# Two experts with fixed places, an earlier first norm, squares taken as values become final, and all w_mod batches ahead of the expert weights, in a one-core decoder trunk

## The chip, the cores and the metric

The kernel runs on one core of one Trainium2 chip. Its time is the device time of one execution in microseconds; the median of three runs is quoted. Everything is computed in float32 (the counting matmuls of the router use bfloat16, which holds their whole numbers exactly).

## The reference, cut to what matters

Two layers, 512 prompt tokens and 32 sample tokens (8 sequences of 4), width 1024.

```python
for i in range(2):
    mod = silu(c) @ w_mod[i] + b_mod[i]            # w_mod[i]: 1024 x 6144, 24 MB
    sh1, sc1, g1, sh2, sc2, g2 = split(mod, 6)
    h = rmsnorm(x, norm_g[i, 0]) * (1 + sc1) + sh1
    mix = pool_mixer(h) if i == 0 else recurrent_block(h)
    x = x + g1 * mix
    h2 = rmsnorm(x, norm_g[i, 1]) * (1 + sc2) + sh2
    x = x + g2 * moe(h2)     # 16 experts of 6 MB; best group of 4, then top 2 in it
y = rmsnorm(x, final_g)
```

`pool_mixer` takes running means over 2, 4, 8 and 16 tokens in four channel groups and multiplies each group by a 256 x 256 matrix. In `moe` each token goes to two experts; an expert is a gate, an up and a down matrix of 1024 x 512.

## The kernel before, in words

**Layout.** x and h are kept transposed: 128 partitions by 8 chunks by 544 tokens (`xT`, `hT`). Stages are separated by `stage_end`, a barrier of TensorE, ScalarE, VectorE and GpSimd over one semaphore; SyncE, which only issues loads, doesn't take part in it.

**Weights.** SyncE issues all large loads in one order, written out in `load_mod`, `load_moe` and `load_lru`. A piece is 1 MB. w_mod is 48 pieces (six batches of 8, batches 0 to 2 for layer 0, 3 to 5 for layer 1) that go round a ring of 12: the load of piece u waits until TensorE has used piece u - 12 (`mod_used`, raised in `mod`). After w_mod come 96 pieces of expert weights per layer, in 18 places: the ring of 12, two in `hT`, four in `work`. A place is loaded again when its last use is over (`wait_used`).

**Routing.** The experts are ranked by their token counts. Position 0 is the fullest. `GROUP_CAPS` says how many places of 32 tokens each position has (44 in all, 11 tiles of 4 places); tokens beyond it would go to overflow tiles, which run only where there are any. SyncE reads the ranking (`order`, ready with `order_ready`) before it loads an expert. Of a tile with one expert in all four places `spans` makes 128-wide matmuls, of any other four 32-wide ones side by side.

**A norm** is `norm`: ScalarE squares 5 chunks and VectorE 3, TensorE adds them up over the partitions (`mean`), ScalarE takes the root, VectorE the reciprocal, TensorE spreads it over the partitions, VectorE multiplies and ScalarE applies scale and shift (L1321, L1324 and L989 are the last three).

**The stages of layer 0**: TensorE transposes inputs between the parts of w_mod batch 0; norm 0; `pool_mix` (pooling on VectorE, the 256 x 256 matmuls and w_mod batches 1 to 3 on TensorE); norm 1; routing (VectorE's chain, with w_mod batches 4 and 5 put between on TensorE); the experts; the results added up. Layer 1 has norm 2, the recurrent block, norm 3, routing, experts and the last norm. In the routing of layer 1 the rows of x are also stored to DRAM through two buffers (`x_row`, L1064), for the last norm.

The functions that the change touches:

## Time and profile before

| | us |
|---|---|
| median of 3 runs (lowest, highest) | 1042.67 (1042.09, 1043.49) |
| profiled execution, its own time | 1042.29 |
| its span, first to last instruction | 1040.5 |
| TensorE busy | 867.1 (83%) |
| VectorE busy | 297.9 (29%) |
| ScalarE busy | 199.0 (19%) |
| bytes moved by DMA | 311.31 MB |
| mean granted TensorE clock | 0.912 |

The profiled execution lies within the three runs, 0.38 below their median, and 1.8 of it lie outside the span. A busy share is a mean over stages with different limits, so the rows below are read by their place in time. In a row of a timeline the first number is the start in us, the second how long the merged instructions took, and the square bracket the idle time before them with what ended it.

### The profile page before, as it was taken

To read this page: it belongs to the slowest core of one execution; us is meant where nothing else is said; L and a number is where in the kernel's file an instruction comes from. 1 tells how busy PE (TensorE), PEld (TensorE's weight loads), DVE (VectorE), ACT (ScalarE), POOL (GpSimd) and SP (SyncE) were. 2 spreads that over 40 slices of the span, in tenths; PEclk is the share of its full clock that TensorE was granted. 3 is DMA by queue.
4 is the path that set the end of the run, shared out by engine and by line. 5 is a ranking of instruction groups with operands and counts; after the bars stand their busy time and mean duration, and the time that the engine had idled before them with its cause. 6 is when DMAs were issued, how large, how long until landed. Compare 5 with 4: busy or idle time off the path is not lost.

```text
span 1040.5 us, 14093 instructions
## 1 busy us (share of the span) xinstructions
PE 867.1 (83%) x5770; PEld 446.4 (43%) x5770; DVE 297.9 (29%) x672; ACT 199.0 (19%) x355; POOL 61.8 (6%) x142
## 2 busy tenths in 40 slices
PE   2778777999999998359999999964599999999930
PEld 0433433443333332248887888743244333333210
DVE  2494470110010110363320256065110110010018
ACT  1230511000110000231111851262110000010014
POOL 1000010000011000000000000000101000011000
PEclk9989688999999999659999999967599999999975
DMA  8999989999999999592020000017999999999983
GB/s 272 413 415 422 420 323 418 422 421 420 414 420 420 420 421 375 194 389 86 1 81 1 1 1 1 6 54 277 423 421 406 331 320 408 421 420 420 422 323 145
DMA packets 58834, 311.31 MB, mean 299 GB/s; under 512 B 8173, under 2 KB 11549, under 8 KB 28041
## 3 DMA queue, kind: packets, MB, share of 16 engines
q1 hardware_dynamic: 46416, 278.98, 66.3%
q0 software_dynamic: 6336, 17.83, 4.4%
q10 hardware_dynamic: 6017, 13.58, 3.6%
q8 instruction: 47, 0.77, 0.3%
q14 instruction: 18, 0.15, 0.0%
HBM read 294.68 MB, written 21.28 MB: 304 GB/s over the span
## 4 chain that ended last, share of the span: by engine, by line
PE 69%; DMA 12%; DVE 8%; ACT 3%; issue 1%; SPq 1%; ACTq 0%; PEldq 0%; POOLq 0%; POOL 0%; PEld 0%; DVEq 0%
PE banks L666 27%; PE banks L688 13%; PE banks L862 12%; DMA ring<-in_moe_w_down_dram 5%; PE banks L915 3%; PE banks L907 3%; PE banks L884 3%; PE banks L635 2%; DMA ring<-in_w_mod_dram 2%; ACT hT L989 2%; DMA work<-h_rows,toks 2%; PE banks L589 1%; DVE work L1206 1%; DMA work<-y_rows 1%; SPq L421 1%
## 5 line engine op out<-in xcount | busy, mean ns | idle before, releaser
L666 PE MATMUL banks<-ring,work 128*32 128x512 f32 (+1 forms) x1280 | 240.3, 594 | 2.7 <-DMA hT<-in_moe_w_up_dram 2.7
L688 PE MATMUL banks<-ring,work 128*32 128x512 f32 (+1 forms) x992 | 155.6, 593 | 4.4 <-DMA ring<-in_moe_w_down_dram 4.4
L862 PE MATMUL banks<-hT,ring 128*128 128x272 f32 x512 | 120.8, 398 | 7.4 <-ACTq L365 6.6
L666 PEld LDWEIGHTS banks<-ring,work 128*32 128x32 f32 (+1 forms) x1280 | 72.4, 118 | 115.8 <-issue 113.4
L666 PE MATMUL banks<-work 128*32 128x512 f32 (+1 forms) x592 | 113.6, 594 | 0.8 <-DMA work<-in_moe_w_up_dram 0.8
L862 PEld LDWEIGHTS banks<-hT,ring 128*128 128x128 f32 x512 | 98.5, 193 | 29.3 <-ACTq L365 6.8
L666 PE MATMUL banks<-hT,work 128*32 128x512 f32 (+1 forms) x368 | 92.2, 612 | 1.7 <-DVE work L1549 1.7
L688 PEld LDWEIGHTS banks<-ring,work 128*32 128x32 f32 (+1 forms) x992 | 50.9, 118 | 94.1 <-issue 92.0
L1566 DVE COPY work<-banks 128x512 f32<-128x512 f32 x22 | 15.2, 691 | 218.7 <-PE banks L688 218.7
L553 PE MATMUL banks<-ring,work 128*32 128x512 f32 x384 | 47.9, 638 | 19.4 <-DMA ring<-in_w_mod_dram 19.4
L1558 DVE TENSOR_TENSOR work<-work,banks 128x512 f32<-128x512 f32 x22 | 15.1, 687 | 143.8 <-PE banks L666 143.8
L1088 ACT COPY work<-banks 128x256 f32<-128x256 f32 x22 | 8.2, 372 | 229.9 <-PE banks L672 229.9
L1092 ACT COPY work<-banks 128x512 f32<-128x512 f32 x22 | 12.9, 585 | 201.0 <-PE banks L688 201.0
L666 PEld LDWEIGHTS banks<-work 128*32 128x32 f32 (+1 forms) x592 | 31.9, 114 | 43.5 <-issue 42.8
L1752 POOL DMA_INDIRECT y_rows<-work,yrows x22 | 22.3, 1016 | 452.6 <-DVE work L1566 452.6
L635 PE MATMUL banks<-ident,work 128*128 128x128 f32 x176 | 26.2, 295 | 16.3 <-DMA work<-h_rows,toks 16.3
L666 PEld LDWEIGHTS banks<-hT,work 128*32 128x32 f32 (+1 forms) x368 | 25.8, 123 | 30.2 <-issue 27.2
L635 PEld LDWEIGHTS banks<-ident,work 128*128 128x128 f32 x176 | 23.1, 195 | 30.4 <-issue 30.4
L553 PEld LDWEIGHTS banks<-ring,work 128*32 128x32 f32 x384 | 11.1, 113 | 50.4 <-issue 25.7
L884 PE MATMUL banks<-work,ring 128*128 128x272 f32 x128 | 29.6, 393 | 1.0 <-issue 1.0
L915 PE MATMUL banks<-work,ring 128*128 128x272 f32 x128 | 29.9, 393 | 0.1
L907 PE MATMUL banks<-work,ring 128*128 128x272 f32 x128 | 29.6, 393 | 0.4 <-issue 0.4
(256 smaller groups left out, 837.9 us busy)
## 6 DMA issues: line engine op xcount, KB each, us to landing
ring<-in_moe_w_down_dram SPq DMA_DIRECT2D x58, 1024.0 KB, 19.0
ring<-in_w_mod_dram SPq DMA_DIRECT2D x48, 1024.0 KB, 24.1
ring<-in_moe_w_up_dram SPq DMA_DIRECT2D x40, 1024.0 KB, 15.3
ring<-in_moe_w_gate_dram SPq DMA_DIRECT2D x36, 1024.0 KB, 15.4
work<-in_moe_w_up_dram SPq DMA_DIRECT2D x18, 1024.0 KB, 22.5
hT<-in_moe_w_gate_dram SPq DMA_DIRECT2D x14, 1024.0 KB, 16.2
work<-in_moe_w_gate_dram SPq DMA_DIRECT2D x14, 1024.0 KB, 17.9
hT<-in_moe_w_up_dram SPq DMA_DIRECT2D x6, 1024.0 KB, 14.1
```

The lines of the kernel that those rows point to most:

```text
L553: last = pe.matmul(bk[j * QW:(j + 1) * QW, :], scT[:, i, :], piece[u % MRING][:, j * HALF:(j + 1) * HALF], start=(i == 0), stop=(i == SPB ...
L635: last = pe.transpose(bank[4 + c // 4][:, (c % 4) * P:(c % 4 + 1) * P], xg[b].rearrange("t (p k) -> t k p", k=DC)[:, c, :], ident[:, :])
L666: last = pe.matmul(bank[part][c0:c0 + cn, :], xe[b][:, k, c0:c0 + cn], w[:, kk, :], start=(k == 0), stop=(k == DC - 1))
L688: last = pe.matmul(bank[2 + half][c0:c0 + cn, :], hidT[b][:, k, c0:c0 + cn], w[:, kk, half * HALF:(half + 1) * HALF], start=(k == 0), stop ...
L862: last = pe.matmul(bank[2 * (i % 2) + h][:, 0:H2], w[:, k, :], hT[:, k, h * H2:(h + 1) * H2], start=(k == 0), stop=(k == DC - 1))
L884: last = pe.matmul(bank[4 * (i % 2) + 2 * which + h][:, 0:H2], wai[:, which, g, k, m * P:(m + 1) * P], xcT[:, BC * g + k, h * H2:(h + 1) * ...
L907: ins = pe.matmul(bank[m][:, 0:H2], w_out(k, m), ybT[:, k, 0:H2], start=(k == 0), stop=(k == DC - 1))
L915: last = pe.matmul(bank[m % 4][:, 0:H2], w_out(k, m), ybT[:, k, H2:T], start=(k == 0), stop=(k == DC - 1))
L989: ins = act.activation(hT[:, c, 0:S], hT[:, c, 0:S], ACT.Identity, scale=gainT[:, layer, which, c, 0:1], bias=shiftT[:, layer, which, c, 0:1])
L1558: dve.tensor_tensor(hid[b], sg[b], bank[1][:, :], ALU.mult).then_inc(q["hid_done"], 1)
L1566: dve.tensor_copy(ys[b][:, HALF:D], bank[3][:, :]).then_inc(q["ys_copied"], 1)
L1752: pool.indirect_dma_start(y_rows[l], bass.IndirectOffsetOnAxis(yrows[b][:, :], 0), ys[b], None, bounds_check=2 * T - 1, oob_is_err=False). ...
```

## The change

1. **Fixed experts.** Experts 0 and 1 always get positions 14 and 15, with three places of 32 tokens each (`FIXED`, `fixed_last`), and stand first in the row of tiles. The other 14 are ranked as before, with places 4 x 3, 3 x 5, 2 x 5 and 1. Their 12 pieces go to the ring of 12, and SyncE can issue them without `order`.
2. **First norm.** The transposes of x and the sum of squares, root and spreading of norm 0 come before w_mod batch 0; scale and shift (5 chunks on ScalarE, 3 on VectorE) follow it, with a barrier on either side. The load of x is issued ahead of w_mod. The load of the pool matrices (`pw`) stays behind the second of these barriers.
3. **Squares.** In norms 1, 2 and 3 the squares are taken chunk by chunk, or tile by tile, in the stage before, as the last sums of x become final, and the mean and root are in that stage too.
4. **w_mod.** Batch 2 moves behind the third pool group, batch 3 to the start of routing, batches 4 and 5 behind the matmuls that make the token lists. All loads of w_mod are still ahead of the experts in SyncE's order.
5. **Buffers.** `htok` and `x_row` have five buffers each in place of two, so that ScalarE waits for no store of them.

```diff
-    GROUP_CAPS = [4] * 3 + [3] * 6 + [2] * 7
-    GROUP_OF = [p for p, n in enumerate(GROUP_CAPS) for _ in range(n)]
+    FIXED = 2
+    RANKED = NE - FIXED
+    GROUP_CAPS = [4] * 3 + [3] * 5 + [2] * 5 + [1] + [3] * FIXED
+    PLACE_ORDER = [*range(RANKED, NE), *range(RANKED)]
+    GROUP_OF = [p for p in PLACE_ORDER for _ in range(GROUP_CAPS[p])]
...
+    SQ_BY_ACT = (SQ_ACT, DC, NPT, 2 * DC)
+    SQ_BY_DVE = (DC - SQ_ACT, 1, 1, 1)
+    AFFINE_ACT = 5
+    MEAN_BANK = (0, 3, 4, 4)
+    MOD_SLOT = [u % MRING for u in range(AHEAD)]
+    MOD_LAST = {MOD_SLOT[u]: u + 1 for u in range(AHEAD)}
...
-        htok = [ys[0], ys[1]]
+        htok = [work[:, n:n + D] for n in (11264, 15360, 16384, 17408)] + [ys[0]]
-        x_row = [work[:, D:2 * D], work[:, 4 * D + 3 * F:5 * D + 3 * F]]
+        x_row = [work[:, D:2 * D], work[:, 4 * D + 3 * F:5 * D + 3 * F], ys[1], work[:, 13312:13312 + D], work[:, 14336:14336 + D]]
...
+            def load_fixed(l, u):
+                p, part, h = u
+                x = SLOT[u]
+                if l == 0:
+                    sp.wait_ge(mod_used, MOD_LAST[x])
+                elif x < 2:
+                    sp.wait_ge(o_added, 2 * DC)
+                else:
+                    sp.wait_ge(lru_used, max(x // 2 + 1, 4 if x < 4 else 0))
+                load_piece(l, p - RANKED, 2 * part + h, piece[x], piece_loaded[x])
...
             def load_moe(l):
-                sp.wait_ge(rt[l]["order_ready"], l + 1)
                 expert = {}
                 for u in LOADS:
                     p, part, h = u
+                    if p >= RANKED:
+                        load_fixed(l, u)
+                        continue
+                    if not expert:
+                        sp.wait_ge(rt[l]["order_ready"], l + 1)
...
                         sp.wait_ge(rt[l]["list_ready"], 2)
+                        for b in range(2):
+                            sp.wait_ge(rt[l][f"rows_stored{b}"], 16 * ((NT + 1 - b) // 2))
                         if l == 0:
-                            sp.wait_ge(mod_done, DEPTH * NBATCH)
+                            sp.wait_ge(mod_done, AHEAD // SPB)
+                        else:
+                            sp.wait_ge(x_rows_stored[1], 16 * (NT - 3))
...
-            load_mod(0, range(0, 2))
             sp.dma_start(xtok, x_prompt[0].rearrange("(j p) d -> p j d", p=P)).then_inc(in_loaded, 16)
-            load_mod(0, range(2, NSL))
+            load_mod(range(NSL))
...
+            def mean_pool(n):
+                chunks = [2 * g + m for g in GROUP_ORDER for m in range(2)]
+                pe.wait_ge(mixed_added, 6)
+                for i, c in enumerate(chunks):
+                    pe.wait_ge(sq_ready, sum(SQ_BY_ACT[:n]) + i + 1)
+                    for q in range(CT):
+                        mean_part(n, q, c, i == 0, i == DC - 1)
+                mean_samples(n)
...
                 for n, g in enumerate(GROUP_ORDER):
-                    if n == 2:
+                    if n == 3:
                         mod(2)
...
                 mod_turn(2)
-                mod(3)
-                mod_turn(3)
+                mean_pool(1)
                 stage_end(pe, "pe")
...
                 sample_logits(l)
+                if l == 0:
+                    mod(3)
...
                         counts()
+                        if l == 0:
+                            mod_turn(3)
...
-                if l == 0:
-                    mod(4)
-                    mod_turn(4)
-                else:
+                if l == 1:
...
                 last.then_inc(r["list_out"], 1)
                 if l == 0:
+                    mod(4)
+                    mod_turn(4)
                     mod(5)
                     mod_turn(5)
...
+            mean(0)
+            pe.wait_ge(silu_c, 1)
+            mod(0)
+            pe.wait_ge(state_loaded, 16 * 3)
+            pe.wait_ge(normed, DC)
+            turn_rows(state_groups(), n)
+            mod_turn(0)
+            stage_end(pe, "pe")
...
+            norm_root(0)
             mod_rows(0)
             stage_end(act, "act")
+            for c in range(AFFINE_ACT):
+                affine(0, 0, c)
+            stage_end(act, "act")
             act.dma_start(pw, pool_w[0].rearrange("g (k p) n -> p g k n", p=P)).then_inc(poolw_loaded, 16)
...
-                own(dve.scalar_tensor_tensor(key_e, count, float(NE), iota_e[:, :], ALU.mult, ALU.subtract))
+                own(dve.scalar_tensor_tensor(key_e, count, float(NE), fixed_last[:, :], ALU.mult, ALU.subtract))
```

The order of instructions shows three places. First ScalarE at the start, from the copy of w_mod batch 0 (L975 before, L1071 after) to the load of the pool matrices (`in_pool_w_dram`), squares (into `hT` from `xT`) and scale and shift (L989, L1079). Before:

```order
L975 COPY work<-banks 128x512
L979 DMA work<-in_pool_w_dram 128x8x256
L983 ACTIVATE hT<-xT 128x544 x5
L985 ACT_TABLE_LOAD
L985 ACTIVATE work<-banks,consts 128x136
L989 ACTIVATE hT<-hT,shiftT,gainT 128x512 x8
```

and now:

```order
L1083 ACTIVATE hT<-xT 128x544 x5
L1076 ACT_TABLE_LOAD
L1076 ACTIVATE work<-banks,consts 128x136
L1071 COPY work<-banks 128x512
L1079 ACTIVATE hT<-hT,shiftT,gainT 128x512 x5
L1094 DMA work<-in_pool_w_dram 128x8x256
```

The load of the pool matrices was issued before norm 0 and is now issued behind all of it. Second, TensorE at the start of routing in layer 0: logits (L720, L796; samples L727, L803), their transpose (L729, L805), the transposes of h (L755, L833), w_mod (L553, L591). Before:

```order
L720 MATMUL banks<-hT,rw_flat 32x128 x32
L727 MATMUL banks<-rw_flat,hT 32x16 x8
L729 MATMUL banks<-ident,work 128x128
L755 MATMUL banks<-ident,hT 128x128 x24
L742 MATMUL banks<-picks,before_b 128x16
```

and now:

```order
L796 MATMUL banks<-hT,rw_flat 32x128 x32
L803 MATMUL banks<-rw_flat,hT 32x16 x8
L805 MATMUL banks<-ident,work 128x128
L591 MATMUL banks<-ring,work 32x512 x32
L833 MATMUL banks<-ident,hT 128x128 x24
```

W_mod batch 3 now stands between the logits and the first transpose of h. Third, TensorE from the end of the counts (L744, L822) to the end of routing; L787 and L864 make the token lists, L564 and L602 transpose a batch's result. Before:

```order
L744 MATMUL banks<-picks,ones_b 128x16 x5
L755 MATMUL banks<-ident,hT 128x128 x8
L755 MATMUL banks<-ident,hT 32x128 x8
L553 MATMUL banks<-ring,work 32x512 x32
L564 MATMUL banks<-ident,work 128x128 x4
L787 MATMUL banks<-work 128x42 x10
```

and now:

```order
L822 MATMUL banks<-picks,ones_b 128x16 x5
L602 MATMUL banks<-ident,work 128x128 x4
L833 MATMUL banks<-ident,hT 128x128 x8
L833 MATMUL banks<-ident,hT 32x128 x8
L864 MATMUL banks<-work 128x42 x10
L591 MATMUL banks<-ring,work 32x512 x32
```

Batch 4 stood ahead of the token lists and now stands behind them.

## Rows read from the trace of the kernel before

**Rows 1.** The page, part 2: DMA rate in 40 slices of 26 us.

```profile
GB/s 272 413 415 422 420 323 418 422 421 420 414 420 420 420 421 375 194 389 86 1 81 1 1 1 1 6 54 277 423 421 406 331 320 408 421 420 420 422 323 145
```

**Rows 2.** Windows: busy time by engine; last columns DMA share, GB/s.

```profile
130.00:144.00 14.00, 8.73 (x76) 4.39 (x80) 12.36 (x50) 3.30 (x6) 0.00 (x0) 0.76 0.64 234
```

**Rows 3.** Timeline of TensorE and SyncE's queue at w_mod batch 4.

```profile
139.58 7.17 PE L553 MATMUL banks<-ring,work 128*32 128x512 f32 x64
140.81 2.90 SPq L404 DMA_DIRECT2D ring<-in_w_mod_dram  x4
```

**Rows 4.** Timeline of TensorE, the end of layer 0's experts.

```profile
416.27 3.64 PE L688 MATMUL banks<-ring,work 128*32 128x512 f32 x32 [1.27 <-DMA ring<-in_moe_w_down_dram]
```

**Rows 5.** Timeline of TensorE: w_mod batch 0, first and fourth pool group.

```profile
38.29 1.06 PE L553 MATMUL banks<-ring,work 128*32 128x512 f32 x8 [1.22 <-DMA ring<-in_w_mod_dram]
69.47 1.98 PE L621 MATMUL banks<-work 128*128 128x512 f32 x4
89.59 1.96 PE L621 MATMUL banks<-work 128*128 128x512 f32 x4
93.91 0.64 PE L564 MATMUL banks<-ident,work 128*128 128x128 f32 x4
```

**Rows 6.** Load of the pool matrices: timeline, then time to landing.

```profile
42.93 0.39 ACTq L979 DMA_DIRECT2D work<-in_pool_w_dram  x1
work<-in_pool_w_dram ACTq DMA_DIRECT2D x1, 1024.0 KB, 26.5
```

**Rows 7.** Chain of waits: norm 0, end of w_mod batch 3, norm 1.

```profile
51.41 5.05 ACT hT L989 x7
...
103.99 1.11 PE banks L553 x8
107.76 3.89 PE banks L589 x64
112.07 1.01 DVE work L1321
```

**Rows 8.** Windows after a pause of TensorE; third column from the end: clock.

```profile
58.00:60.00 2.00, 2.00 (x12) 1.33 (x10) 1.97 (x4) 0.79 (x2) 0.00 (x0) 0.50 1.03 414
```

**Rows 9.** Timeline of VectorE in the pool stage: third group's windows.

```profile
75.42 0.27 DVE L1348 COPY work<-work 128x240 f32<-128x240 f32 x1
81.09 1.41 DVE L1375 SCALAR_TENSOR_TENSOR xT<-banks,gateT,xT 128x512 f32<-128x512 f32 x2
```

**Rows 10.** Timeline of ScalarE and TensorE in layer 0's routing.

```profile
126.90 0.27 ACT L1039 ACTIVATE work<-work 128x80 f32<-128x80 f32 x1 [0.43 <-ACT work L1045]
148.56 0.71 PE L787 MATMUL banks<-work 128*128 128x42 bf16 x10 [0.43 <-DVEq L1519]
```

**Rows 11.** Timeline of VectorE before norm 2 and before norm 3.

```profile
448.29 0.42 DVE L1206 TENSOR_TENSOR xT<-xT,small 128x256 f32<-128x256 f32 x1
453.91 1.00 DVE L1321 RECIPROCAL work<-work 128x136 f32<-128x136 f32 x1 [3.06 <-ACT work L985]
678.10 0.42 DVE L1206 TENSOR_TENSOR xT<-xT,gbT 128x256 f32<-128x256 f32 x1
683.45 1.00 DVE L1321 RECIPROCAL work<-work 128x136 f32<-128x136 f32 x1 [2.79 <-ACT work L985]
```

**Rows 12.** Timeline of VectorE, ScalarE and TensorE in layer 1's routing.

```profile
718.18 0.67 DVE L1516 TENSOR_TENSOR work<-work,row_parts 128x210 bf16<-128x210 f32 x2
722.96 1.07 ACT L1064 COPY work<-banks 128x512 f32<-128x512 f32 x2 [8.21 <-DMA x_rows<-work]
728.96 0.89 PE L787 MATMUL banks<-work 128*128 128x42 bf16 x10
```

**Rows 13.** Chain of waits: starts of tiles 2 to 4, layer 0.

```profile
196.62 0.89 PE banks L635 x8
218.58 0.89 PE banks L635 x8
241.22 0.89 PE banks L635 x8
```

More of the change, by code:

```diff
@@ L590, in mean, with mean_part, mean_samples @@
                                          start=(c == squares[0]), stop=(c == squares[-1]))
                 last.then_inc(mean_ready, 1)
+                spread_root(n)
+            LAST_OWN = S - (CT - 1) * QT
+            def mean_part(n, q, c, start, stop):
+                w = QT if q < CT - 1 else LAST_OWN
+                pe.matmul(bank[MEAN_BANK[n]][q * QW:(q + 1) * QW, 0:w], mean_w[:, :], hT[:, c, q * QT:q * QT + w],
+                          start=start, stop=stop)
+            def mean_samples(n):
+                own_cols = LAST_OWN
+                pe.wait_ge(sq_dve, sum(SQ_BY_DVE[:n]) + 1)
+                for c in range(DC):
+                    last = pe.matmul(bank[MEAN_BANK[n]][(CT - 1) * QW:CT * QW, own_cols:QT], mean_w[:, :], hT[:, c, S:T],
+                                     start=(c == 0), stop=(c == DC - 1))
+                last.then_inc(mean_ready, 1)
@@ new lines, in mean_pool, with mean_tiles @@
+            def mean_pool(n):
[6 more added lines that the diff above has]
+                mean_samples(n)
+            def mean_tiles(n, qs):
+                pe.wait_ge(sq_ready, sum(SQ_BY_ACT[:n]) + min(qs[-1] + 2, NPT))
+                for c in range(DC):
+                    for q in qs:
+                        mean_part(n, q, c, c == 0, c == DC - 1)
@@ L592, in mean, with mean_lru, spread_root @@
+            def mean_lru(n):
+                tails_out = 10
+                for c in range(DC):
+                    pe.wait_ge(sq_ready, sum(SQ_BY_ACT[:n]) + max(tails_out, min(2 * c + 3, 2 * DC)))
+                    for q in range(CT):
+                        mean_part(n, q, c, c == 0, c == DC - 1)
+                mean_samples(n)
+            def spread_root(n):
                 pe.wait_ge(rstd_ready, n + 1)
@@ L1264, in _ @@
             own(dve.tensor_scalar(row_parts[:, 1, :], row_parts[:, 1, :], quarter[:, 0:1], None, ALU.add))
+            own(dve.tensor_copy(fixed_last[:, :], iota_e[:, :]))
+            for e in range(FIXED):
+                dve.memset(fixed_last[:, e:e + 1], 1e5 * (e + 1))
             own(dve.tensor_copy(invcnt[:, :], iota_e[:, 0:16]))
@@ L1537, in moe @@
                 if l == 0:
+                    mod_out(3)
                     mod_out(4)
```

193 lines of the change are left out of this document (121 added, 72 removed).

## The prediction

> **What bounds the kernel now.** I read the rate of DMA over the span first, because a weight-bound kernel shows there whether anything is left. It stands at 413 to 422 GB/s from the second slice to the fifteenth, with one dip to 323, and is near zero in the middle of layer 1 [rows 1]. So layer 0 is one long transfer up to the end of its experts, and layer 1 is not: its recurrent block runs on TensorE, and its experts have slices of 331 and 320 GB/s, where the loads wait for free places.
>
> Next the dip. From 130 to 144 the rate is 234 GB/s [rows 2], against 421 that is 14 x (1 - 234/421) = 6.2 us lost. TensorE starts w_mod batch 4 at 139.58, and SyncE issues the last four pieces of w_mod from 140.81 [rows 3]: the ring of 12 is full until batch 4 is used. After that nothing holds the transfers up. 100 pieces of 1.049 MB and 11 tiles' gathers and scatters of 0.52 MB each way are 116 MB, at 420 GB/s 277 us; 140.81 + 277 = 418, and the last half of the last down product starts at 416.27, behind its weights [rows 4]. **Layer 0 therefore ends at a fixed distance from the moment at which TensorE finishes the first piece of batch 4.** What TensorE does earlier than that in this layer is worth nothing, unless it moves that moment.
>
> Last the chain that ended last, read for what stands ahead of batch 4 and for layer 1's serial stretches; its parts are used below.
>
> **The start of layer 0, and the pool matrices.** The transposes of x no longer stand behind four pieces of w_mod, which looks like a gain. But batch 0 still can't end before its last piece, 38.29 + 1.06 = 39.35 [rows 5]. From there to the issue of the pool matrices (42.93) it was 3.6 us; now five scale-and-shift steps of 5.05/7 = 0.72 us and one more barrier (0.7, an estimate) stand in between [rows 6, 7]: 42.93 + 3.6 + 0.7 = 47.2 at best. If x comes late or batch 0 runs cold, TensorE ends batch 0 up to 7 us later: 54. I take 49, near the lower end, since x is now first in the queue. That load took 26.5 us to land [rows 6], beside a SyncE queue that never runs dry, which is as full afterwards. It landed at 42.93 + 26.5 = 69.4, and the first pool group started at 69.47 [rows 5]: this load ended the wait, and nothing ahead of it in the stage helps. Now it lands at 49 + 26.5 = 75.5 (73.7 to 80.5).
>
> The Trainium skill (DMA: Bandwidth & Descriptors, "Anatomy of one DMA") gives 2 us plus bytes at 436 GB/s, so 4.4 us for this megabyte; the row contradicts it sixfold, and by that rule the load would be hidden, which is rival A. The same page under "Queues, rings and completion order" says that each engine takes a packet from every queue in turn, by which small packets of one queue wait for the large ones of the other each time; by that rule the 26.5 stays.
>
> **From the pool matrices to norm 1.** VectorE's additions stand ahead of its third and fourth windows, so the wait passes on. Two products of a group took 93.91 - 89.59 = 4.3 us at full clock [rows 5]; TensorE has now been idle since batch 1, and after a shorter pause it ran at half clock [rows 8], so I take 7.3 (4.3 to 8.6), and 0.7 for the addition: 83.5. Windows of the third group 81.09 - 75.42 = 5.7 [rows 9]: 89.2. Third group 4.3: 93.5. Batch 2, now here, 7.2 as batch 4 [rows 3]: 100.7. Fourth group 4.3, transposes 0.6: 105.6. The mean, 3.9 [rows 7]: 109.5. Samples, root and barrier 1 (estimate): 110.5. The second group, the fourth window and the squares (0.5 to 0.6 each) lie beside. Before, the reciprocal came at 112.07 [rows 7], late because batch 3's last piece was used only at 103.99. That wait is gone, and what is late next is this chain: a gain of only 1.6 us, with what the early squares save inside it.
>
> **From norm 1 to batch 4.** ScalarE's exponential waits for its copies of the first transposes, and those now stand behind batch 3: 7.2 us and some 0.8 for a clock that is half there, 8. VectorE's whole routing chain hangs on the exponential. 126.90 - 1.6 + 8 = 133.3, 6.4 later; the token lists go from 148.56 to 155.0 [rows 10]. Batch 4 used to fill the wait ahead of the lists; now it starts 0.6 behind them, 155.6 against 139.58 [rows 3], 16.0 later, and its first piece is cold after that wait, 1 more. Against that I set 1 us of waiting for places in the last tile of before. **Layer 0 ends 16 us later** (1 with rival A's start of norm 1, 24 with both upper bounds). The fixed experts don't help here: their places are the ring's, and free up only behind batches 4 and 5. Five buffers for h save ScalarE its waits, none of them on this path. The few new constants on VectorE lie beside the loads of the first 20 us.
>
> **Norm 2.** Last sum of x done at 448.71, reciprocal at 453.91 [rows 11]. Of the 5.2 us stay a square of the last tile, half a mean, the samples and the root, 2.9 together (estimate): 2.3 saved (0 to 4).
>
> **Layer 1.** Norm 3, likewise: 678.52 to 683.45 is 4.9, of which squares of samples, their short mean, root and barrier stay, 1.8: 3.1 saved. Then the lists. VectorE had them ready at 718.85, but TensorE made them at 728.96, behind transposes of x that waited for stores through two buffers (8.21 us in one place) [rows 12]. With five buffers ScalarE's copies take some 1.5 us each, five of them end at about 718.8: 10.1 saved. Gathers still compete with weights; no change (2 us either way). What is added: places of four 32-wide matmuls where one expert filled a tile, 22.64 - 21.96 = 0.7 us in two tiles and little in the first [rows 13], 1.5, and places held by an expert that spans two tiles, 0.6 (0 to 3). In layer 0 both lie beside the transfers. **Layer 1: -3.1 - 10.1 + 2.1 = -11.1.** The fixed experts' early loads (30 us of transfers ahead of the ranking) buy nothing: TensorE had weights when the tokens came, and the experts' stretch then follows its pace.
>
> **The sum.** 16 - 2.3 - 11.1 = +2.6. The profiled execution took 1042.29, so 1044.9, which against the shown median of 1042.67 is 1045.
>
> **The rivals.**
> A, faster: the pool matrices don't bind. For: x is free of w_mod ahead of it, the stage itself starts some 8 us sooner, and SyncE's queue may leave the load more room once the ring is full. Against: 26.5 us and a start 0.04 after the landing. Then the chain runs from batch 1, whose last piece lands 8 x 2.5 us behind 38.29, at 58, is used and turned by 60 to 61, and norm 1 comes 35 behind that, at 95: 17 earlier in place of 1.6, batch 4 0.6 late, layer 0 +1, total 1 - 2.3 - 11.1 = -12.4: 1030.
> B, no change: the same mechanism, with a warm TensorE in the first group and in batch 3 (-4) or a load issued at 47.2: total -1 to +1.5, 1043.
> C, clearly slower: x late, batch 0 cold, both at the upper bound: 1052. For it speaks that w_mod loads can then run dry twice more, ahead of batches 2 and 3.
> D, overflow: the fixed experts have room for 96 tokens, the last ranked one for 32. Counted from the reference's inputs, experts 0 and 1 get 66 and 72 in layer 0, 77 and 32 in layer 1, and the smallest of the others 28 and 31, so no tile overflows; a tile more is over 22 us of TensorE. A count of 31 against 32 leaves one token of margin: 1%.
> The turning point of A against the forecast: a sum of zero needs norm 1's reciprocal at 108, so pool matrices landing at 73.
>
> **How the numbers follow.** My forecast (1044 to 1049) 0.40, C 0.13, B 0.22, A with what lies between it and B 0.24, D 0.01. A measurement of this kernel tells 0.2% (2.1 us) from no change. Faster: A and the lower end of B, 0.26. Same: most of B and the lower edge of the forecast, 0.25. Slower 0.49. The range reaches into A on one side, to C's value on the other: 1031 to 1052; the forecast's own is 1040 to 1050.
>
> **What would show it.** First pool group at 75 or so, not before 73; norm 1's reciprocal near 110; batch 4 near 156; two further dips of the DMA rate ahead of batches 3 and 4, near 115 and 150; layer 0's last product near 432; list matmuls of layer 1 ready 10 us sooner after norm 3. Wrong it would be if the pool matrices land within 10 us, or if the loads go on while batch 4 waits.

## The result, and the profile after

| | before | after |
|---|---|---|
| median (lowest, highest) of 5 runs, us | 1043.49 (1042.09, 1045.75) | 1049.5 (1048.76, 1050.86) |
| profiled execution, its span | 1042.29, 1040.5 | 1050.07, 1048.2 |
| mean granted TensorE clock | 0.912 | 0.916 |

The ratio is 1.0056, 95% interval 1.004 to 1.0073: slower by 0.6%; the medians are 6.0 us apart. The profiled executions are 7.8 apart, their spans 7.7; what follows accounts for the 7.7.

The profile page's DMA rate in 40 slices, now 26.2 us each, answers to [rows 1]:

```profile
GB/s 270 416 414 352 305 284 410 421 421 419 421 415 421 395 419 422 219 329 285 1 81 1 0 1 1 1 215 339 373 365 313 324 320 413 419 386 420 421 307 147
```

The one dip of before (323) has become three slices: 352, 305, 284. Windows over the three gaps (last column GB/s, third from the end the granted clock), which answer to [rows 2]:

```profile
92.00:95.00 3.00, 3.00 (x26) 1.26 (x28) 2.90 (x7) 0.48 (x1) 0.00 (x0) 1.00 0.21 63
114.00:124.00 10.00, 9.66 (x85) 3.21 (x85) 2.91 (x9) 4.35 (x7) 2.09 (x3) 0.50 0.38 131
148.00:158.00 10.00, 5.70 (x34) 1.79 (x38) 6.70 (x22) 0.00 (x0) 1.58 (x3) 0.50 0.25 81
```

Each stands ahead of a batch of w_mod, batches 2, 3 and 4 in turn: the queue has filled the ring and waits until TensorE uses the next piece. The timelines around them, TensorE if not said otherwise (start, duration, then line and operation), answer to [rows 3, 5, 7 and 10]:

```profile
38.97 1.94 PE L591 MATMUL banks<-ring,work 128*32 128x512 f32 x8 [1.49 <-DMA ring<-in_w_mod_dram]
48.89 0.39 ACTq L1094 DMA_DIRECT2D work<-in_pool_w_dram  x1
75.32 3.78 PE L698 MATMUL banks<-work 128*128 128x512 f32 x4 [12.91 <-DMA work<-in_pool_w_dram]
92.86 7.07 PE L591 MATMUL banks<-ring,work 128*32 128x512 f32 x64
107.67 1.00 DVE L1444 RECIPROCAL work<-work 128x136 f32<-128x136 f32 x1 [0.31 <-POOLq L389]
118.81 9.72 PE L591 MATMUL banks<-ring,work 128*32 128x512 f32 x64
130.66 0.27 ACT L1153 ACTIVATE work<-work 128x80 f32<-128x80 f32 x1 [0.43 <-ACT work L1157]
152.30 0.86 PE L864 MATMUL banks<-work 128*128 128x42 bf16 x10 [8.47 <-DVEq L1670]
153.09 9.64 PE L591 MATMUL banks<-ring,work 128*32 128x512 f32 x64
432.69 0.63 PE L764 MATMUL banks<-work 128*32 128x512 f32 x3 [1.27 <-DMA ring<-in_moe_w_down_dram]
```

Norm 1's reciprocal comes 4.4 us sooner than before, the exponential 3.8 later, the lists 3.7 later, batch 4 13.5 later, and layer 0's last product 432.69 - 416.27 = 16.4 later. In layer 1 the last sum and the reciprocal of norms 2 and 3 [rows 11], the lists, the first tile's transposes [rows 12], and the copies that end the last three tiles:

```profile
465.09 0.42 DVE L1339 TENSOR_TENSOR xT<-xT,small 128x256 f32<-128x256 f32 x1
468.10 1.00 DVE L1444 RECIPROCAL work<-work 128x136 f32<-128x136 f32 x1 [2.12 <-POOLq L389]
692.78 0.43 DVE L1339 TENSOR_TENSOR xT<-xT,gbT 128x256 f32<-128x256 f32 x1
694.92 1.00 DVE L1444 RECIPROCAL work<-work 128x136 f32<-128x136 f32 x1 [1.26 <-POOLq L389]
730.55 0.71 PE L864 MATMUL banks<-work 128*128 128x42 bf16 x10 [0.59 <-DVEq L1670]
744.92 1.94 PE L711 MATMUL banks<-ident,work 128*128 128x128 f32 x8 [13.65 <-DMA work<-h_rows,toks]
960.84 0.69 DVE L1718 COPY work<-banks 128x512 f32<-128x512 f32 x1 [10.04 <-PE banks L764]
985.57 0.69 DVE L1718 COPY work<-banks 128x512 f32<-128x512 f32 x1 [12.14 <-PE banks L764]
1006.77 0.69 DVE L1718 COPY work<-banks 128x512 f32<-128x512 f32 x1 [9.25 <-PE banks L764]
```

The same points of the kernel before that no earlier row shows (transposes of the first tile, copies of the last two):

```profile
741.97 1.94 PE L635 MATMUL banks<-ident,work 128*128 128x128 f32 x8 [12.12 <-DMA work<-h_rows,toks]
979.81 0.69 DVE L1566 COPY work<-banks 128x512 f32<-128x512 f32 x1 [10.04 <-PE banks L688]
999.63 0.69 DVE L1566 COPY work<-banks 128x512 f32<-128x512 f32 x1 [9.16 <-PE banks L688]
```

The lag behind before, point by point:

| | lag there, us | step | predicted |
|---|---|---|---|
| layer 0's last product | +16.4 | +16.4 | +16 |
| reciprocal of norm 2 | +14.2 | -2.2 | -2.3 |
| reciprocal of norm 3 | +11.5 | -2.7 | -3.1 |
| lists of layer 1 | +1.6 | -9.9 | -10.1 |
| first tile's transposes | +2.95 | +1.4 | 0 (2 either way) |
| last tile's copy | +7.1 | +4.2 | +2.1 |
| end of the span | +7.7 | +0.6 | 0 |

### The profile page after: what moved, and what is told of

It reads as the page before. It is cut to its first block and busy times, and to the rows that moved or that the text cites. A ratio compares the mean times of both kernels' runs of the same rounds, so it can differ in the third digit from the quotient of the medians.

```text
span 1048.2 us, 15929 instructions
## 1 busy us (share of the span) xinstructions
PE 870.9 (83%) x6682; PEld 429.5 (41%) x6682; DVE 295.2 (28%) x672; ACT 203.2 (19%) x367; POOL 61.8 (6%) x142
## 5 line engine op out<-in xcount | busy, mean ns | idle before, releaser
L742 PE MATMUL banks<-ring,work 128*32 128x512 f32 x1872 | 271.9, 599 | 10.6 <-DMA ring<-in_moe_w_up_dram 7.7
L742 PE MATMUL banks<-work 128*32 128x512 f32 x624 | 141.5, 593 | 0.0
L764 PE MATMUL banks<-ring,work 128*32 128x512 f32 x1008 | 129.4, 596 | 0.6 <-DMA hT<-in_moe_w_down_dram 0.4
L742 PEld LDWEIGHTS banks<-ring,work 128*32 128x32 f32 x1872 | 73.0, 110 | 138.6 <-issue 133.3
L1718 DVE COPY work<-banks 128x512 f32<-128x512 f32 x22 | 15.2, 691 | 222.9 <-PE banks L764 222.9
L742 PE MATMUL banks<-hT,work 128*32 128x512 f32 x320 | 71.9, 594 | 0.0
L764 PEld LDWEIGHTS banks<-ring,work 128*32 128x32 f32 x1008 | 36.7, 110 | 72.7 <-issue 72.5
L764 PE MATMUL banks<-work 128*32 128x512 f32 x240 | 58.6, 600 | 3.7 <-DMA work<-in_moe_w_down_dram 2.4
L764 PE MATMUL banks<-hT,work 128*32 128x512 f32 x160 | 51.5, 604 | 1.7 <-DMA work<-in_moe_w_down_dram 1.7
L1203 ACT COPY work<-banks 128x512 f32<-128x512 f32 x22 | 12.9, 586 | 205.1 <-PE banks L764 205.1
L591 PE MATMUL banks<-ring,work 128*32 128x512 f32 x384 | 49.4, 665 | 3.6 <-DMA ring<-in_w_mod_dram 3.6
L742 PEld LDWEIGHTS banks<-work 128*32 128x32 f32 x624 | 35.8, 110 | 39.3 <-issue 38.3
L711 PE MATMUL banks<-ident,work 128*128 128x128 f32 x176 | 26.2, 294 | 14.9 <-DMA work<-h_rows,toks 13.7
L968 PE MATMUL banks<-work,ring 128*128 128x272 f32 x128 | 29.6, 393 | 1.0 <-issue 1.0
L698 PE MATMUL banks<-work 128*128 128x512 f32 x32 | 17.7, 678 | 15.0 <-DMA work<-in_pool_w_dram 12.9
L999 PE MATMUL banks<-work,ring 128*128 128x272 f32 x128 | 29.9, 393 | 0.1
## 6 DMA issues: line engine op xcount, KB each, us to landing
ring<-in_moe_w_gate_dram SPq DMA_DIRECT2D x42, 1024.0 KB, 11.5
```

What stands on the lines that cost most here:

```text
L591: last = pe.matmul(bk[j * QW:(j + 1) * QW, :], scT[:, i, :], piece[MOD_SLOT[u]][:, j * HALF:(j + 1) * HALF], start=(i == 0), stop=(i == SP ...
L698: pe.matmul(bank[MIX_BANK[i % 4]][:, :], pw[:, g, k, m * P:(m + 1) * P], pooledT[:, 2 * g + k, 0:S], start=(k == 0), stop=(k == 1))
L711: last = pe.transpose(bank[4 + c // 4][:, (c % 4) * P:(c % 4 + 1) * P], xg[b].rearrange("t (p k) -> t k p", k=DC)[:, c, :], ident[:, :])
L742: last = pe.matmul(bank[part][c0:c0 + cn, :], xe[b][:, k, c0:c0 + cn], w[:, kk, :], start=(k == 0), stop=(k == DC - 1))
L764: last = pe.matmul(bank[2 + half][c0:c0 + cn, :], hidT[b][:, k, c0:c0 + cn], w[:, kk, half * HALF:(half + 1) * HALF], start=(k == 0), stop ...
L968: last = pe.matmul(bank[4 * (i % 2) + 2 * which + h][:, 0:H2], wai[:, which, g, k, m * P:(m + 1) * P], xcT[:, BC * g + k, h * H2:(h + 1) * ...
```

## The experiments

All ratios are to the kernel before. Its median was 1043.49 beside the changed kernel's 1049.5, 1043.81 in the first set of four runs, 1043.53 in the second, 1043.1 in the third, so medians of different sets compare to about 1 us. "The changed kernel" is the one of the prediction, at 1049.5. A batch is called warm where the granted clock was 1.00 throughout, cold where it began at 0.50. None of the runs takes back the early norm 0 or the early squares alone.

### Where batches 3 and 4 stand

```diff
+                if l == 0:
+                    mod(4)                 # ahead of the wait for list_in
...
                 last.then_inc(r["list_out"], 1)
                 if l == 0:
-                    mod(4)
                     mod_turn(4)
```

> The changed kernel with one move taken back: w_mod batch 4 runs on TensorE ahead of the wait for the token lists, as in the kernel before. My theory: layer 0's experts end at a fixed distance from the moment batch 4 frees its places, and the third gap in the rate of DMA (148 to 158 us at 81 GB/s in the changed kernel) is this wait. Batch 4 then starts when the transposes of h end, near 144 instead of 153.1, that gap closes (8 us), layer 0's last down product starts near 424 instead of 432.7, and the whole takes 1041 (1039 to 1043) instead of 1049.5. Rival: the experts of layer 0 are longer because of the fixed experts' tiles and places; then batch 4's move gives at most the 2.5 us of its cold products and the time stays above 1047.

Measured: 1041.92, ratio 0.9985 (0.9971 to 0.9999), 7.6 below the changed kernel. TensorE's batch 4, then the window in the place of the third gap:

```profile
142.53 7.07 PE L591 MATMUL banks<-ring,work 128*32 128x512 f32 x64
```

```profile
150.00:158.00 8.00, 3.38 (x22) 1.63 (x26) 4.84 (x22) 0.26 (x1) 2.06 (x4) 0.67 1.01 427
```

Batch 4 starts 10.6 us sooner and warm, the gap is gone, the copy that ends layer 0's experts comes at 427.55 instead of 436.38.

With batch 3 returned as well:

```diff
                 mod_turn(2)
+                mod(3)
                 mean_pool(1)
...
                 sample_logits(l)
-                if l == 0:
-                    mod(3)
```

> The changed kernel with batches 3 and 4 of w_mod back where the kernel before has them: batch 3 ahead of the mean of norm 1, batch 4 ahead of the wait for the token lists. Against the run with batch 4 alone moved back (1041.9) it tells what batch 3's new place is worth. My theory: norm 1's reciprocal comes 7 us later (near 115) and the exponential follows 14.8 us behind it instead of 23, so the exponential and batch 4 (near 142.5) stay where they are within 1 us; batch 3's places come free 12 us earlier, but the queue then runs dry ahead of batch 4 instead of ahead of batch 3; the time stays within 3 us of 1041.9. Rival: the gap of 7 us ahead of batch 3 (114 to 124 us) is lost by itself; then batch 3's return gives 5 to 7 us, 1035 to 1037.

Measured: 1038.76, ratio 0.9953 (0.9933 to 0.9972). The reciprocal moved to 114.35, batch 4 to 141.24, layer 0's experts end at 424.74, 2.8 sooner than with batch 4 alone. The median is 3.2 us below that run, just outside the 3 that I allowed and about half of what the rival gave: the gap ahead of batch 3 costs something by itself.

### The pool matrices

```diff
             stage_end(act, "act")
+            act.dma_start(pw, ...).then_inc(poolw_loaded, 16)
             for c in range(AFFINE_ACT):
                 affine(0, 0, c)
             stage_end(act, "act")
-            act.dma_start(pw, ...).then_inc(poolw_loaded, 16)
```

> The changed kernel with the load of the pool matrices issued ahead of ScalarE's five scale-and-shift steps of norm 0 instead of behind them and a barrier; still one load on ScalarE's queue. My theory: the 26.4 us run from the issue, since a packet of this load is taken for each packet of SyncE's queue; issued near 45.2 instead of 48.9 it lands near 71.6, the first pool group starts there instead of at 75.3, and all that follows comes 3.7 us sooner: 1045.8 (1044 to 1048). Rival: the landing is set by what SyncE's queue has in flight, which is the same in both; then it lands at 75 whenever it is issued, and the time stays at 1049.

Measured: 1045.09, ratio 1.0021 (1.0009 to 1.0033).

```profile
43.97 0.39 ACTq L1091 DMA_DIRECT2D work<-in_pool_w_dram  x1
70.46 3.78 PE L698 MATMUL banks<-work 128*128 128x512 f32 x4 [6.80 <-DMA work<-in_pool_w_dram]
```

Issued 4.9 us sooner, landed 4.9 sooner: the 26.4 us run from the issue. 4.4 of the 4.9 reach the end.

Then the load in two halves, on two queues (TensorE waits for both):

```diff
-            act.dma_start(pw, pool_w[0]...).then_inc(poolw_loaded, 16)
+            act.dma_start(pw[:, 2:4], pool_w[0]...[:, 2:4]).then_inc(poolw_loaded, 16)
...
+            pool.dma_start(pw[:, 0:2], pool_w[0]...[:, 0:2]).then_inc(poolw_by_pool, 16)
...
                 pe.wait_ge(poolw_loaded, 16)
+                pe.wait_ge(poolw_by_pool, 16)
```

> The changed kernel with the load of the pool matrices cut in two halves of 0.5 MB, one issued by ScalarE as now and one by GpSimd on its own queue, both right after the same barrier. My theory: the megabyte took 26.4 us because its packets of 1 KB take turns with the 8 KB packets of SyncE's queue; with half the packets in each of two queues both land about 14 us after the issue (12 to 17), near 63 instead of 75.3, the first pool group starts there, and everything up to batch 4 comes 8 to 12 us sooner, as does the end: 1040 (1037 to 1044). Rival: the load waits for what SyncE's queue has in flight, whatever its own packets are; then both halves still land 24 to 27 us after the issue and the time stays at 1049. Second rival: the load comes sooner, but batch 2's last piece or the windows on VectorE then end the wait and take back more than half.

Measured: 1040.73, ratio 0.9977 (0.9966 to 0.9987), 8.8 below the changed kernel. The time from issue to landing (last column), and the first pool group:

```profile
work<-in_pool_w_dram ACTq DMA_DIRECT2D x1, 512.0 KB, 17.3
work<-in_pool_w_dram POOLq DMA_DIRECT2D x1, 512.0 KB, 9.8
```

```profile
65.54 3.23 PE L700 MATMUL banks<-work 128*128 128x512 f32 x4
```

The halves were not alike, and neither took the 12 to 17 us that I had given. GpSimd's queue cut its half into 144 packets (3.6 KB each, an estimate from 0.52 MB), ScalarE's into some 512 of 1 KB (an estimate from the packets between 0.5 and 2 KB in the rows of 45 to 80 us). That the fewer packets are why GpSimd's half lands sooner is likely but not shown, since the queue differs as well. The group starts 9.8 us sooner (1.3 of them by an earlier issue, 47.60 for 48.89), right behind the transposes of batch 1, the reciprocal comes at 98.63 (9.0 sooner), and 8.8 reach the end. The rival of both runs, that the load waits for what SyncE's queue has in flight whatever its own issue and packets, falls.

The same halves in the kernel before:

> The kernel before, with its load of the pool matrices in two halves on two queues, the same edit that gave 8.8 us in the changed kernel. My theory: there the load was not the only thing late. The halves land near 60 instead of 69.4, but the windows on VectorE are ready only near 66 since norm 0 is done later, and the end of the stage hangs on the last piece of w_mod batch 3 (used at 103.99) whatever the groups do; norm 1's reciprocal stays within 1 us of 112 and the time within 2 us of 1043.5. Rival: the load binds there in the same way; then the first group, norm 1 and the end come 3 to 9 us sooner, 1035 to 1040.

Measured: 1043.16, ratio 0.9999 (0.999 to 1.0009). The first group started at 71.36 and the reciprocal came at 110.48 (112.07 before). My reason was half wrong: not the windows on VectorE but batch 1 on TensorE, which ended at 70.2, stood ahead of the group. That the end of the stage hangs on batch 3's last piece (used at 104.16) held. The trace of the kernel before shows the same thing, which I had missed; the row right ahead of its first pool group is

```profile
68.80 0.65 PE L564 MATMUL banks<-ident,work 128*128 128x128 f32 x4 [0.72 <-ACT work L975]
```

TensorE worked until 69.45 and started the group at 69.47, with no idle time between: the load, landed at 69.4, held up one weight load by 0.2 us and no matmul. So the late load binds only in the changed kernel, where it is issued 6 us later and batch 1 is done 7 sooner.

### The fixed experts

```diff
-    FIXED = 2
-    GROUP_CAPS = [4] * 3 + [3] * 5 + [2] * 5 + [1] + [3] * FIXED
+    FIXED = 0
+    GROUP_CAPS = [4] * 3 + [3] * 6 + [2] * 7
...
-    slots = [(x - XRING, x) for x in range(MRING, XRING)]
+    slots = [(n - XRING, x) for n, x in enumerate([MRING, MRING + 1, *range(MRING), *range(MRING + 2, XRING)])]
...
```

> The changed kernel without fixed experts: the places per rank and their order as in the kernel before (4,4,4,3,...,2), all sixteen ranked, nothing loaded ahead of the ranking; the order of w_mod, the norms and the five buffers stay as changed. My theory: the experts of layer 1 took 4.4 us longer than before for two reasons that both come from the fixed experts, tiles of four runs of 32 places where one expert filled a tile (0.8 us over the second and fourth tile) and weights that come late for the last two tiles since places are held longer (3.5 us). Without them layer 1's experts take 222.7 us between the first and the last tile's copy, as before, layer 0 ends within 1 us of the changed kernel's, and the whole takes 1045 (1043.5 to 1046.5). Rival: the last tiles are slow since the gathers and scatters meet the loads at another phase, whatever the places; then the time stays at 1049. Second rival: the early loads of 12 pieces were worth something, and it gets slower.

Measured: 1043.28, ratio 1.0 (0.9985 to 1.0014), 6.2 us below the changed kernel, more than the 3 to 6 that I had given. TensorE's waits for weights in layer 1's last two tiles, with fixed experts (first block of lines, the changed kernel) and without (second block, with the copies that end these tiles):

```profile
976.90 0.63 PE L764 MATMUL banks<-ring,work 128*32 128x512 f32 x3 [0.36 <-DMA hT<-in_moe_w_down_dram]
981.87 0.59 PE L764 MATMUL banks<-work 128*32 128x512 f32 x1 [1.33 <-DMA work<-in_moe_w_down_dram]
986.84 3.64 PE L742 MATMUL banks<-ring,work 128*32 128x512 f32 x32 [1.33 <-DMA ring<-in_moe_w_up_dram]
991.81 3.64 PE L742 MATMUL banks<-ring,work 128*32 128x512 f32 x32 [1.32 <-DMA ring<-in_moe_w_up_dram]
997.94 1.00 PE L764 MATMUL banks<-hT,work 128*32 128x512 f32 x1 [0.89 <-DMA work<-in_moe_w_down_dram]
```

```profile
982.02 3.64 PE L748 MATMUL banks<-work 128*32 128x512 f32 x32 [0.31 <-DMA work<-in_moe_w_up_dram]
986.99 0.62 PE L748 MATMUL banks<-ring,work 128*32 128x512 f32 x2 [1.33 <-DMA hT<-in_moe_w_up_dram]
993.15 3.64 PE L770 MATMUL banks<-ring,work 128*32 128x512 f32 x32 [0.91 <-DMA ring<-in_moe_w_down_dram]
998.12 3.64 PE L770 MATMUL banks<-ring,work 128*32 128x512 f32 x32 [1.33 <-DMA ring<-in_moe_w_down_dram]
981.78 0.69 DVE L1724 COPY work<-banks 128x512 f32<-128x512 f32 x1 [10.04 <-PE banks L770]
1001.82 0.69 DVE L1724 COPY work<-banks 128x512 f32<-128x512 f32 x1 [9.12 <-PE banks L770]
```

Without them the last two tiles take 22.64 and 20.04 us, with them 24.73 and 21.20, in the kernel before 22.64 and 19.82. Between the first and the last copy lie 222.95 against 227.05 (222.74 before), and layer 0 ends at the same moment (436.45), although batch 4 started 1.1 us later in this execution. The 0.6 in the tail is gone too. The early loads buy nothing that this kernel's time shows.

The waits listed come to 5.2 us with fixed experts and 3.9 without, which is 1.3 of the 3.3 us between the two kernels' last two tiles. Another 1.5 shows as TensorE's busy time in the last tile, 16.8 against 15.3 us, at a granted clock of 0.92 against 1.00. It isn't the clock that costs it: with fixed experts and a clock of 1.00 (the kernel with two buffers, below) the last tile took 21.00 us all the same, the time then spent waiting. The rate of DMA in these two tiles is the same in the kernel before, the changed one and this one (396 to 422 GB/s), so the loads are late by what they lost before.

> The combined kernel with the fixed experts of the change kept. My theory: the fixed experts cost as much as in the changed kernel or more, 4.4 us in layer 1's tiles, 0.6 in the tail, and up to 3 in layer 0, where with batch 4 in time TensorE no longer has slack to hide their tiles: 1032 (1030 to 1035) against 1025.8. Rival: with the routing no longer late the early loads of 12 pieces pay in one of the layers; then 1026 or less.

Measured: 1033.14, ratio 0.9907 (0.9886 to 0.9928), 7.3 above the combined kernel below: layer 0 ends at 419.05 instead of 416.83, layer 1's experts take 227.2 instead of 222.75. Here the fixed experts cost 2.2 us in layer 0 too.

### Five buffers and the gather behind them

```diff
+                        if j >= 2:
+                            act.wait_ge(x_rows_stored[j % 2], 16 * (j // 2))
...
-                            act.copy(x_row[j][0:w, ...
+                            act.copy(x_row[j % 2][0:w, ...
...
-                        act.dma_start(x_rows[...], x_row[j][0:w, :]).then_inc(x_rows_stored[0 if j < 3 else 1], 16)
+                        act.dma_start(x_rows[...], x_row[j % 2][0:w, :]).then_inc(x_rows_stored[j % 2], 16)
```

> The changed kernel with two buffers for the rows of x in layer 1 instead of five, so that the copies wait for the stores as in the kernel before; the five for h stay. My theory: the token lists of layer 1 come 45.5 us after norm 3's reciprocal instead of 35.6, and the whole takes about 9 us longer, 1058.5 (1056 to 1060). Rival: the gathers that follow are then quicker by more than the 1.5 us that they lost, or the lists wait for VectorE's chain anyway; then it costs under 5 us.

Measured: 1055.24, ratio 1.0118 (1.0098 to 1.0137), 5.7 us above the changed kernel, not 9, and below the range that I gave. In the profiled executions the stretch from norm 3's reciprocal to the last tile's copy is 3.6 longer, so the rival (under 5) is not far off.

```profile
738.74 0.89 PE L864 MATMUL banks<-work 128*128 128x42 bf16 x10
747.91 1.97 PE L711 MATMUL banks<-ident,work 128*128 128x128 f32 x8 [8.29 <-ACTq L389]
```

The lists come 45.4 us behind norm 3's reciprocal (35.6 in the changed kernel), as expected, but the first tile follows them in 9.2 us where the changed kernel takes 14.4. Part of what the buffers save is given back in the gather.

```diff
                         sp.wait_ge(rt[l]["order_ready"], l + 1)
+                        if l == 1:
+                            sp.wait_ge(ts["gathered0"], 16 * (OF_PARITY[0] + 1))
```

> The changed kernel with one wait more on SyncE in layer 1: the loads of ranked experts start only when the first tile's rows have been gathered. Tile 0 needs fixed experts' weights alone, which are there. My theory: the lists came 9.9 us sooner by five buffers, but the gather took 10.4 us from its issue instead of 8.9, and 5.3 in the kernel with two buffers, since it now meets the six loads issued at 722; with these held back it takes about 5.5 us again, tile 0 starts 5 us sooner, and the weights of tile 1 still come in time: 1045 (1043 to 1047) against 1049.5. Rival: 17 us of transfers given away are missed, since the last tiles already waited for weights; then no gain, or up to 10 us slower. Second rival: the gather takes 10 us whatever is beside it.

Measured: 1043.56, ratio 1.0001 (0.9989 to 1.0013), 5.9 below the changed kernel. The gathers' median time to landing, and the first tile's transposes:

```profile
work<-h_rows,toks POOLq DMA_INDIRECT x3, 4.6
```

```profile
736.82 1.94 PE L713 MATMUL banks<-ident,work 128*128 128x128 f32 x8 [7.39 <-DMA work<-h_rows,toks]
```

From the lists (728.71) to the first tile 8.1 us instead of 14.4; the rest of the stage is unchanged (last two tiles 24.59 and 21.11). The lists themselves came 1.8 sooner here, 1.5 of it from layer 0, which the edit doesn't touch: that much profiled executions differ. The fixed experts let the other loads wait, and that earns back what they cost (1043.56, against 1043.28 without them); holding the loads back without fixed experts was not tried, though there, too, the first tile came 14.3 us behind the lists (730.45, 744.70).

### The parts together

The combined kernel has batches 3 and 4 back, the pool matrices on two queues and no fixed experts.

> Batches 3 and 4 back, the pool matrices in two halves on two queues, no fixed experts; kept of the change: norm 0 early, the squares taken as values become final, five buffers. By my theory the gains add where they sit in different stretches: batch 4 starts near 133 (139.6 in the kernel before), layer 0's last down product near 411 (416.3 before), norms 2 and 3 give 5 and the lists of layer 1 with their slower gathers 8: 1025 (1022 to 1030) against 1043.8 before. Rival: the part of the gain ahead of batch 4 is not paid out, since layer 0 then waits for its transfers all the same; then 1031 to 1034.

Measured: 1025.81, ratio 0.9839 (0.9809 to 0.9868). Batch 4, the wait of its transposes for VectorE, and batch 5:

```profile
136.64 7.07 PE L598 MATMUL banks<-ring,work 128*32 128x512 f32 x64
149.83 1.09 PE L609 MATMUL banks<-ident,work 128*128 128x128 f32 x4 [3.51 <-DVE modT L1418]
150.85 9.59 PE L598 MATMUL banks<-ring,work 128*32 128x512 f32 x64
```

Batch 4 was later than the 133 I gave, since batch 3 waited for its own last pieces (used at 104.6), the last product came at 413.14 (411 expected), and the sum still fell within 1 us of 1025.

Then batch 4 in two parts (the lines against the combined kernel):

```diff
                     if j == 2:
+                        if l == 0:
+                            mod(4, range(0, 4))
                         counts()
...
-                    mod(4)
+                    mod(4, range(4, SPB))
```

> The combined kernel with the first four pieces of w_mod batch 4 used earlier, ahead of the token counts, where TensorE waits some 6 us for VectorE; the other four stay behind the transposes of h. My theory: the gap in the transfers ahead of batch 4 closes, as four places come free some 9 us sooner; layer 0 ends 4 to 8 us earlier than in the combined kernel, the whole near 1019 (1017 to 1023). Rival: the four products (3.6 us at full clock, 4.8 at half) delay the counts and by them the lists, or the queue had not run dry there; then within 2 us of the combined kernel, or slower.

Measured: 1025.59, ratio 0.9825 (0.9804 to 0.9846): nothing that can be told from the combined kernel, where I had expected 1019. The rate ahead of the experts was full (no slice from the third to the tenth under 413 GB/s), but the eleventh fell to 376 (407 in the combined kernel): from 243 us on SyncE issued its loads at the same moments in both, to 0.1 us, so loads that come sooner meet places that are not free yet.

Last, batch 5 in two parts as well (the lines against the kernel just shown):

```diff
+                    mod(5, range(0, 4))        # ahead of the wait for list_in
...
                 if l == 0:
-                    mod_turn(4)
-                    mod(5)
+                    mod(5, range(4, SPB))
+                    mod_turn(4)
                     mod_turn(5)
```

> The combined kernel with batch 4 in two parts, and batch 5 treated likewise: its first four pieces run ahead of the wait for the token lists, the other four right behind the lists, and the transposes of batch 4, which wait 3.5 us for VectorE, come after them. My theory: in the combined kernel the transfers no longer bind ahead of the experts, TensorE does: from the lists at 145.6 to the first tile at 163.1 it waits 3.5 us for VectorE and runs batch 5 in 9.6. With 4 pieces less there and the wait covered, the first tile starts near 159, when its rows are gathered, and the whole takes 1022 (1020 to 1024). Rival: layer 0 ends with its last transfer as before, or the gather is later than 159; then it stays within 1.5 us of 1025.6.

Measured: 1024.98, ratio 0.9823 (0.9806 to 0.9841), where I had expected 1022.

```profile
159.48 1.95 PE L720 MATMUL banks<-ident,work 128*128 128x128 f32 x8 [6.15 <-DMA work<-h_rows,toks]
```

The first tile started at 159.5 instead of 163.1 as meant, and layer 0's experts ended only 0.7 us sooner (416.12): the first half of the rival, layer 0 ends with its last transfer as before. Of all kernels run this has the lowest median, but it can't be told from the combined one.

## Why the prediction was right, point by point

**What the prediction said of layer 0 held, in a sharper form.** As it stood, a fixed distance from batch 4, it was 2.9 us off: batch 4 started 13.5 later, the layer ended 16.4 later. In the twelve kernels that run batch 4 in one piece the distance from its start to the copy that ends layer 0's experts lies between 280.2 (combined) and 285.0 (batch4_first). Take instead the 14 slices from the second to the fifteenth (in the sixteenth the layer's loads run out), and for each the part of it by which the rate stays under 421 GB/s. For before these parts come to 7.7 us (of which the slice at 323 alone 6.1), for after to 23.7. Taken off the copy that ends layer 0's experts (419.97 and 436.38) they leave 412.2 and 412.7. The other twelve kernels:

| | transfers fall short by, us | experts of layer 0 end | difference |
|---|---|---|---|
| combined_five | 3.5 | 416.12 | 412.7 |
| combined_halves | 4.2 | 416.48 | 412.3 |
| combined | 4.9 | 416.83 | 412.0 |
| combined_fixed | 7.3 | 419.05 | 411.8 |
| before_two_queues | 7.9 | 420.94 | 413.1 |
| both_back | 12.8 | 424.74 | 411.9 |
| pool_two_queues | 13.9 | 426.46 | 412.5 |
| batch4_first | 15.2 | 427.55 | 412.4 |
| pool_early | 18.5 | 431.08 | 412.6 |
| gather_first | 22.2 | 434.84 | 412.6 |
| no_fixed | 23.0 | 436.45 | 413.4 |
| two_buffers | 23.3 | 435.54 | 412.3 |

The last column spans 1.6 us. That the same bytes take the same time at full rate is bookkeeping; what it shows is that the experts end with their transfers in all fourteen. So layer 0 is its transfers at full rate plus the time in which they stand still, wherever that is. Batch 4's start was a good sign of it, and its gap (10 x (1 - 81/421) = 8.1 us) the largest, but the gap ahead of batch 3 (6.9) counts as well, and so does the one ahead of batch 2 (2.5). The forecast named the first two and had the third only in rival C; its working by distance from batch 4 alone would have missed a kernel in which only another gap changes.

**The steps on the way there erred in both directions.** The pool matrices came as forecast (issue 48.89 for 49, landing 75.3 for 75.5, first group 75.32). One argument for it was a misreading, though: in the kernel before, the group's start 0.04 us behind the landing was chance, as TensorE was busy until 69.45 (see the run before_two_queues). What the forecast needed was only that the load would be the later of the two in the changed kernel, and it was, by 12.9 us. From there to norm 1 it was too long by 2.8: the reciprocal at 107.67 for 110.5, mainly since the mean took 2.4 us and not 3.9. Batch 3 was forecast too short: 9.72 us for the 8 taken, at a granted clock of 0.50 (the 1.2 GHz level) up to 124 us, after waits of 1.7 and 1.8 us on either side of the spreading of norm 1's root. That did not show downstream, because the spreading and the transposes around it were 1.5 us quicker than before: the exponential came 23.0 behind the reciprocal, for 22.8 forecast. So the lists were forecast at 155.0 and came at 152.3, and batch 4 started at 153.09 for 155.6. Its own 9.64 us, cold, against 7.17 [rows 3] may have given back 2.5 where I had set 1 for the clock and taken 1 off again; the shortfalls in the table (23.7 against 7.7) give 16.0. The end, +16.4 for +16, owes part of its exactness to two errors that cancelled, and that is luck.

**Norms and lists** held to 0.4 us each: norms 2 and 3 are shorter by 2.2 and 2.7 (put down to the early squares by the trace alone, no run took them back), the lists 9.9 sooner by the buffers (9.8 by the kernel with two).

**What was mis-sized is the term for layer 1's experts: +2.1 forecast, +6.2 measured.** Of it the tiles of four 32-wide matmuls are 0.8 (1.5 forecast); weights that come late are 3.5, all in the last two tiles (0.6 forecast for places held by experts that span two tiles, bound 3). The kernel without fixed experts shows that the fixed experts cause both, but it changes tiles, order and places at once, so that it is the held places stays an argument. The gather and start of the first tile is 1.4 more (0 forecast, 2 either way), shown by the kernel that holds the loads back to be a collision with them; it does not come from the fixed experts, as it stays without them. 0.6 sits behind the last tile and goes with the fixed experts, its mechanism was not tried. The sum thus came out 5 us short, +2.6 against +7.7 in the profiled pair. The measured 1049.5 lies at the upper edge of the forecast (1044 to 1049 in the chances, 1040 to 1050 as its range), inside 1031 to 1052.

**The word "slower" hung on the errors that cancelled in layer 0.** By the forecast's own turning point a reciprocal at 108 meant a sum of zero, and it came at 107.67. Layer 0 ended 16.4 later all the same, since what the transfers lost grew by 16.0. With layer 1's experts as forecast the spans would then lie 3.6 us apart instead of 7.7; the other 4.1 are the mis-sized term. Two bounds are also slightly off in the working: +24 gives 1053 for C, not 1052, and B's two terms give -1.4 and +0.8, not -1 and +1.5.

**The rivals.** A (faster, the load of the pool matrices hidden) is excluded: 12.91 us of waiting for it, and both experiments on it move the end by nine tenths, 4.4 of 4.9 and 8.8 of 9.8. The Trainium skill's fit (DMA: Bandwidth & Descriptors, "Anatomy of one DMA") is stated for loads that GpSimd issues, so the prediction's 4.4 us was an estimate outside its case, and this load took 26.4; on GpSimd's own queue half a megabyte took 9.8 us beside the full queue, where the fit gives 3.2 (an estimate). Its rule on turns (same page, "Queues, rings and completion order") agrees with what the runs show, without being proven by them: half the load on the same queue took 17.3 us for 26.4, and there packets and bytes were halved together. B and C were one mechanism at other sizes; D did not happen, since all 11 tiles and no more ran.

## What to carry to other kernels

When one stage is bound by transfers, don't ask which engine work was moved, but for how long the queue stands still: add up the shortfall of the DMA rate over the stage and see whether its end moves with it. A load issued beside a busy queue can take far longer than its size suggests (26.4 us for 1 MB); issue it early or spread it over queues, and look at its number of packets. Whether it binds is decided by what else was late, and the same edit gave 8.8 us in one kernel and nothing in the other. A wait removed upstream (stores through two buffers) can put the next transfer into a burst of loads; hold those back if something else can run meanwhile.

## What the runs showed of the hardware that was not expected

- GpSimd's queue moved 0.5 MB in 144 packets and 9.8 us where ScalarE's took 17.3 us for the same bytes in packets of 1 KB, beside the same full queue of SyncE.
- A gather of 128 rows of 4 KB landed in 4.2 and 4.6 us with no weight loads issued ahead of it (gather_first, the first two of layer 1; 9.2 for the third, behind the loads), in 8.9 before and in 10.4 in the changed kernel (medians of three) beside weight loads.
- The 64 matmuls of a w_mod batch took 7.07 us at a granted clock of 1.00 and 8.4 to 9.7 us after a pause, where it was 0.84 down to 0.72 on average (the slowest, 9.72 us, began at 0.50 and reached 0.98 after 5 us): up to 2.6 us of TensorE for each moved batch.
